# A weight stream of 273 granules, with every second one issued by Pool instead of SP

### What does this kernel compute?

```python
h = rmsnorm(x, g[0]); proj = h @ w_in                      # 2048 x 7168
aq, ak, av, fz, iv, qz, gz = jnp.split(proj, split_idx, axis=-1)
attn = dilated_attention(aq, ak, av, rel_bias)             # 8 heads of 128
hg = hgrn2(fz, iv, qz, gz, lb_all, hg_norm)                # gated linear recurrence
x = x + rmsnorm(jnp.concatenate([attn, hg], axis=-1) @ w_out, g[1])
hc = rmsnorm(x, g[2]); mn = rmsnorm(mem, g[3])
p = softmax((hc @ w_cq) @ (mn @ w_ck).T * CROSS_HEAD_DIM ** -0.5)   # 4 heads of 512
x = x + rmsnorm((p @ (mn @ w_cv)) @ w_co, g[4])
gate, up = jnp.split(rmsnorm(x, g[5]) @ w_gate_up, 2, axis=-1)      # 2048 x 11264
x = x + rmsnorm((silu(gate) * up) @ w_down, g[6])                   # 5632 x 2048
```

### What does the change do?

The ring granules whose place in the order is odd and at least 11 (131 of them, the last of the stream excepted) are issued by Pool, on the software queue, each with the same two waits. They count on semaphores of their own, one for each place of the ring; a table `landing` holds for each granule its semaphore and the value that says it has landed. SP skips them. The matmuls, the buffers, the sources and the number on the way stay.

```diff
         granule_landed = [sem(f"granule_landed{i}") for i in range(RING)]
+        granule_by_pool = [sem(f"granule_by_pool{i}") for i in range(RING)]
...
+        def by_pool(g):
+
+            return g not in aside and ring_at[g] >= RING and ring_at[g] % 2 == 1 and g < G_END - 1
+
+        landing, turns = {}, {}
+        for g in ring_order:
+            landed = (granule_by_pool if by_pool(g) else granule_landed)[ring_at[g] % RING]
+            turns[landed] = turns.get(landed, 0) + 1
+            landing[g] = (landed, DMA * turns[landed])
...
                 n = ring_at[g]
+                if by_pool(g):
+                    continue
                 if n >= RING:
 
                     sp.wait_ge(granule_used, ring_order[n - RING] + 1)
                 if n >= RING > on_the_way(g):
 
-                    at, turn = (n - on_the_way(g)) % RING, (n - on_the_way(g)) // RING
-                    sp.wait_ge(granule_landed[at], DMA * (turn + 1))
+                    sp.wait_ge(*landing[ring_order[n - on_the_way(g)]])
...
-                pe.wait_ge(granule_landed[n % RING], DMA * (n // RING + 1))
+                pe.wait_ge(*landing[g])
...
+            for g, source in enumerate(stream):
+                if not by_pool(g):
+                    continue
+                n = ring_at[g]
+
+                pool.wait_ge(granule_used, ring_order[n - RING] + 1)
+
+                pool.wait_ge(*landing[ring_order[n - on_the_way(g)]])
+                pool.dma_start(ring[:, n % RING, 0:source.shape[-1]], source).then_inc(granule_by_pool[n % RING], DMA)
```

### What did one profiled run look like?

The page is one execution under the profiler, slowest core; times in us unless marked ns, Lnnn a source line. Parts: engine busy times, 40 slices in busy tenths (PEclk is TensorE's granted clock), DMA queues, the critical chain, the costliest instruction groups (busy, mean ns, idle before and its releaser), DMA issues.

```text
span 856.9 us, 8514 instructions; the slowest of 8 cores (853.9 to 856.9 us)
## 1 busy us (share of the span) xinstructions
PE 623.3 (73%) x3727; PEld 232.2 (27%) x3727; DVE 74.0 (9%) x146; ACT 66.5 (8%) x129; POOL 2.8 (0%) x14
## 2 busy tenths in 40 slices
PE   4998889996778755966556556656666666667997
PEld 1565657892111211711011000100000010002443
DVE  2200264220011100100010000000000000000000
ACT  3200131210030100100010000000000000000000
POOL 1000000000000000000000000000000000000000
PEclk9999999997557678975555555555555555556887
DMA  8999999999999999999999999999999999999997
GB/s 272 341 350 337 332 343 341 344 324 341 338 347 329 344 340 344 327 341 346 346 325 344 336 348 335 346 327 350 343 337 336 346 336 337 338 327 336 343 311 242
DMA packets 42109, 286.41 MB, mean 334 GB/s; under 512 B 4746, under 2 KB 6355, under 8 KB 10452
## 3 DMA queue, kind: packets, MB, share of 16 engines
q1 hardware_dynamic: 41386, 285.41, 98.4%
q10 hardware_dynamic: 688, 0.47, 0.2%
HBM read 285.34 MB, written 0.26 MB: 333 GB/s over the span
## 4 chain that ended last, share of the span: by engine, by line
DMA 98%; SPq 1%; issue 0%; PE 0%; ACT 0%; DVE 0%; DVEq 0%
DMA ring<-in_w_gu 23%; DMA ring<-in_w_down 16%; DMA ring<-in_w_gu_last 10%; DMA ring<-in_w_q 8%; DMA ring<-in_w_cq 6%; DMA ring<-in_w_cv 6%; DMA ring<-in_w_ck 6%; DMA ring<-in_w_co 6%; DMA ring<-in_w_out 4%; DMA ring<-in_w_av 4%; DMA ring<-in_w_gz 3%; DMA ring<-in_w_hv 3%; DMA ring<-in_w_k 3%; SPq L319 1%; PE bank L704 0%
## 5 line engine op out<-in xcount | busy, mean ns | idle before, releaser
L674 PE MATMUL bank<-ring,early 128*32 128x512 f32 (+1 forms) x768 | 166.5, 963 | 98.7 <-DMA ring<-in_w_gu 72.7
L370 PE MATMUL bank<-ring,early 128*32 128x512 f32 x600 | 120.7, 899 | 53.1 <-DMA ring<-in_w_down 25.8
L674 PEld LDWEIGHTS bank<-ring,early 128*32 128x32 f32 x768 | 19.7, 139 | 242.3 <-DMA ring<-in_w_gu 168.1
L471 PE MATMUL bank<-h_t,ring 128*128 128x256 f32 x256 | 59.1, 390 | 6.3 <-DMA ring<-in_w_f 6.3
L471 PEld LDWEIGHTS bank<-h_t,ring 128*128 128x128 f32 x256 | 49.2, 195 | 18.2 <-DMA ring<-in_w_f 8.2
L370 PEld LDWEIGHTS bank<-ring,early 128*32 128x32 f32 x600 | 14.8, 130 | 139.8 <-DMA ring<-in_w_down 59.6
L681 PE MATMUL bank<-ones,consts 128*128 128x256 f32 x132 | 41.0, 456 | 0.0
L399 PE MATMUL bank<-att_t,rows 128*128 128x128 f32 x320 | 37.0, 276 | 1.5 <-DVE att_t L965 0.6
L399 PEld LDWEIGHTS bank<-att_t,rows 128*128 128x128 f32 x320 | 36.3, 192 | 2.3 <-DVE att_t L965 0.8
L377 PE MATMUL bank<-ring,early 128*32 128x512 f32 x128 | 21.0, 739 | 19.1 <-DMA ring<-in_w_ck 18.4
L681 PEld LDWEIGHTS bank<-ones,consts 128*128 128x128 f32 x132 | 27.1, 220 | 26.1 <-issue 22.6
(11 more groups left out here) (148 smaller groups left out, 290.0 us busy)
## 6 DMA issues: line engine op xcount, KB each, us to landing
ring<-in_w_gu SPq DMA_DIRECT2D x64, 1024.0 KB, 12.4
ring<-in_w_down SPq DMA_DIRECT2D x43, 1024.0 KB, 12.1
ring<-in_w_gu_last SPq DMA_DIRECT2D x32, 768.0 KB, 11.7
ring<-in_w_q SPq DMA_DIRECT2D x16, 1024.0 KB, 15.0
ring<-in_w_cq SPq DMA_DIRECT2D x16, 1024.0 KB, 12.5
ring<-in_w_ck SPq DMA_DIRECT2D x16, 1024.0 KB, 12.3
ring<-in_w_cv SPq DMA_DIRECT2D x16, 1024.0 KB, 12.3
ring<-in_w_co SPq DMA_DIRECT2D x16, 1024.0 KB, 12.2
```

Of the source, the lines that this page charges most:

```text
L370: mm = nc.tensor.matmul(tile(to, j), operand, w[:, j * NB:(j + 1) * NB], start=first, stop=last)
L471: mm = nc.tensor.matmul(big[1 + h % 2][:, 0:SEQ], w[:, c * P:(c + 1) * P], h_t[:, c, :], start=c == 0, stop=c == DC - 1)
L674: mm = nc.tensor.matmul(tile(to[half], k, width), op_t[:, i, OWN * j:OWN * (j + 1)], w[:, k * width:(k + 1) * width], start=c == 0, stop=c ...
```

### How long did it take before?

| what | value |
|---|---|
| median of 3 runs | 861.06 us (860.1 to 861.27) |
| the profiled execution's own time | 858.66 us |
| its span, slowest core (all: 853.9 to 856.9) | 856.9 us |
| TensorE busy | 623.3 us (73%) |
| VectorE, ScalarE, Pool busy | 74.0, 66.5, 2.8 us |
| moved by DMA | 286.41 MB, mean 334 GB/s |
| the 96 gate-and-up and 44 down granules | issue to landing 12.4, 11.7 and 12.1 us |

### What was predicted before the run?

The prediction took the DMA stream of weights to bound the kernel. It summed 861.1 + 4 (software granules) + 0.5 (the end), rounded down a little to 864.5 us, with a range of 856 to 881 us.

### What happened to the run time?

Run time went up by 1.0%.

| | before | changed |
|---|---|---|
| median | 860.97 us (4 runs, 860.1 to 861.27) | 869.11 us (4 runs, 867.63 to 871.59) |
| ratio | | 1.010, 95% interval 1.0079 to 1.0122 |
| profiled execution's own time, span | 858.66, 856.9 us | 868.57, 866.7 us |
| spans of the eight cores | 853.9 to 856.9 us | 860.3 to 866.7 us |
| Pool busy | 2.8 us | 72.5 us |

The account below looks back on a forecast made before the run.

Parts of the forecast that it names:

- DMA is the bound, TensorE is not: Whole kernel: the weight stream keeps sixteen DMA engines busy over nearly the whole span; TensorE is only 73% busy.
- Pool's issue is slower by 1 to 2 us, and that costs nothing: At Pool's issues: an estimated 1 to 2 us delay is covered by three granules holding some 9 us of work.
- A small cost of each software granule, 0.03 us times 131, makes 4 us: On the DMA engines: each granule Pool issues costs 1% of 3.1 us, a judgment, 4 us over 131 granules.
- As many are on the way as before, so the engines don't run dry, and the term is 0: In the stream: four stay on the way, two on each queue, so the engines never run dry; cost 0.
- At the end 0.5 us more, because TensorE has one more granule to work off: At the kernel's end: granules land nearer together, leaving TensorE one more to work off, about 0.5 us.
- The rival on the fast side, two queues covering one another's gaps: Over Pool's shared part: rate rises 0.7%, about 856 us; chance of faster by over 0.2% was 0.19.
- The rival on the slow side, one or two of the sixteen DMA engines held back by the software queue: On the DMA engines: every granule waits for the held-back ones, 2%, 878 us; no chance of its own given.

### Why was the prediction right on the side and short on the size?

The main cause: the kernel became 8.1 us slower (860.97 to 869.11 us) because splitting one ordered stream over two queues loses time in two places, and not because a software queue carries a part of it. One is the last granules, the last ten of which have only three on the way: with the seven last of Pool's granules in the feed-forward part given back to SP, the ratio went from 1.0036 to 1.0001, and in the kernel with the whole change but the side transfers (the 5 MB that SP loads beside the ring, three spare granules and two tiles of memory rows) shared between the queues, from 1.0056 to 1.003. The other is the part ahead of the feed-forward one, which alone cost 1.0032. The traces put most of its loss at 150 to 400 us, where TensorE has attention to do between granules and Pool finds the ring full. The two parts add up, within the intervals, to the 1.0071 (1.0051 to 1.0092) that the whole change cost when it was run again. The first runs had 1.010 (1.0079 to 1.0122), and no run accounts for that difference.

Point by point:

- *DMA is the bound, TensorE is not.* Right. From 400 to 700 us the slowest core moved 340 GB/s before and after, and TensorE was busy for 70% of the changed kernel's span.
- *Pool's issue is slower by 1 to 2 us, and that costs nothing.* Right that it costs nothing in the even stream, and the slowness was less than assumed. Pool took 0.50 us from the wait's end to the issue and SP 0.03 us; with every granule from the twelfth to the last but one on one software queue, the kernel took 858.73 against 858.3 us, ratio 1.0008 (0.9996 to 1.002).
- *A small cost of each software granule, 0.03 us times 131, makes 4 us.* This term failed; it was a judgment with no row under it. 261 software granules on one queue cost nothing that can be told from zero (1.0008), and 63 of them beside SP's queue in the feed-forward part gave 1.0001 (0.9992 to 1.001). Its 4 us stood in for a loss of another kind, so the right side of the forecast was luck as far as this term goes.
- *As many are on the way as before, so the engines don't run dry, and the term is 0.* This step failed too. It counted granules on the way in the steady state, where four are on the way and each granule waits for one of its own queue, and spoke for the whole kernel. A share that one engine can't use because the ring is full isn't open to the other. In the changed kernel Pool waited 17.6 us for a free place at 361 to 379 us, and the slowest core moved 300 GB/s from 350 to 400 us where 338 had gone before. When the change was run again the eight cores moved 325 to 338 GB/s there, so the size of that one dip is not typical; that the part ahead of the feed-forward one costs time is shown by its ratio, 1.0032 (1.0023 to 1.0041). For the last ten granules its premise does not hold: with three on the way each waits for one of the other queue.
- *At the end 0.5 us more, because TensorE has one more granule to work off.* The mis-sized term: the last granules cost 0.35% of 858 us, 3.0 us (0.26% and 2.2 us in the other pair). The prediction thought of TensorE's last matmuls; the loss is in the arrival, with links of 5.6, 12.2 and 8.3 us in the chain of waits where SP alone had 9.2 to 9.4 us each.
- *The rival on the fast side, two queues covering one another's gaps.* Not seen: 340 GB/s and 340.
- *The rival on the slow side, one or two of the sixteen DMA engines held back by the software queue.* Not seen either, since one software queue alone was as fast (1.0008).

The terms add up to 865.6 us, which was rounded down to 864.5 us; the kernel took 869.11 us: 3.5 us of loss forecast, 8.1 us measured. The side was right. But the 4 us that made most of the forecast belonged to something that costs nothing to be seen, and a term put at 0 and one put at 0.5 us carried the loss.

The Trainium skill, DMA: Bandwidth & Descriptors, section "Issuing engines are not separate DMA queues", says that DMAs of all issuing engines run on the same sixteen engines and interleave, and that issuing from several only saves the issue time. The trace agrees in the even stretch (340 GB/s before and after). The issue time to be saved was 0.02 to 0.03 us in a link of 12 us, and over the whole kernel the second queue cost 8.1 us.

What stays open. A first theory, that the queues drift apart and that this is the loss, did not hold: with each queue bound to within one granule of the other the ratio was 1.0062 (1.0041 to 1.0082), against 1.0071. Sharing the side transfers between the queues in whole tiles left 1.003 when SP alone issued the last 14 granules, as much as the part ahead of the feed-forward one cost without any sharing. Cut in halves the same transfers gave 1.0047 with Pool still issuing its last granules. The time with less than 1.25 MB outstanding (issued and not yet moved) at 150 to 400 us was then about 1 us in place of 7.7 us, but the intervals don't settle whether that was a gain. So the place of the second half of the loss is shown and its mechanism isn't: that little outstanding work next to a full ring is what costs is argued from the traces. One thing could hide a small cost of the 63 granules: TensorE's granted clock. In the kernel before, the slowest core's TensorE was busy for 19.98 of the 20 us from 820 to 840 us, at a granted clock of 0.81; with those 63 granules issued by Pool it was busy for 16.63 us at 1.00. No run tells a cost in the stream from a gain at the end. Nor was it tried to keep four on the way to the end instead of three, which would show whether the small number is what makes the last granules dear.

### What carries over to other kernels?

Here one queue kept the DMA engines busy over the whole span, and a second one gave nothing; in such a kernel the thing left to ask is what it breaks. A rule of flow control such as "at most k on the way, ring of m" is written for one ordered stream. Split over two issuers it can hold less work ready where it was tight: beside side transfers, with a full ring and at the end. In this kernel the loss lay in the stretches with those places, though how it comes about is not shown. A cost put into a sum without a row under it should be tested by asking where in the span it would show: two parts of the kernel changed alone, and one queue alone, told it from the real one.

### What did the runs show of the hardware?

- A software queue carrying 93.1% of the engines' time was as fast as the hardware one (ratio 1.0008, 0.9996 to 1.002), though Pool took 0.50 us from the end of a wait to the issue and 0.53 us for the issue itself, where SP took 0.03 and 0.33 us.
- When two queues had granules waiting, each got about half of the rate (an estimate: two granules, 2.1 MB, in 12 us are 175 GB/s of 340). A granule took 12 us from issue to landing with two granules on each queue, and where SP's stood behind three spare ones they took 20.5 us while Pool's took 12.4 us.
- With the change the eight cores ended further apart: 6.7 us between first and last on average against 3.4 us before, which is part of the measured time, as the slowest core sets it. Two queues alone do not do that: with Pool in the feed-forward part but for the last 14 granules it was 4.0 against 3.9 us.
- With the change TensorE's granted clock was higher: 0.726 to 0.760 on the eight cores of the changed kernel against 0.669 to 0.720 before, without any gain in time.
